# Heads in pairs of column halves in the first branches, and compression products inside the second block's input product

## The chip, the cores and the metric

The kernel runs on eight cores of one Trainium2 chip. Each core has five engines: TensorE (PE, with PEld for its weight loads), VectorE (DVE), ScalarE (ACT), GpSimd (POOL) and SyncE (SP), which here only issues transfers. The metric is the time in device microseconds of the slowest core. Cores don't talk to each other in this kernel.

## The reference, cut to what matters

Two blocks run one behind the other on x of 512 tokens by 1024 channels, all in float32. The first has four attention branches of four heads of 64 channels each; the second an NSA mixer (compressed, selected and window attention), a gated MLP over tokens, and a feed-forward.

```python
# first block (names as in the kernel: fox, moba, sb, swa)
proj = rms_norm(x, norm_gain) @ w_in                 # q, k, v and gate of each branch
p    = softmax(scores)                               # fox, moba; swa with a sink in the sum
a    = exp(log_sigmoid(z) + suffix)                  # sb: no division by a sum
o    = p @ v                                         # per head: 512 x 512 by 512 x 64
y    = concat(o_fox * silu(fg), o_moba * silu(mg), o_sb * silu(sg), o_swa * silu(wg))
x    = x + y @ w_out

# second block
q, k_c, v_c, k_s, v_s, k_w, v_w, gate_logits, u, v = split(rms_norm(x) @ w_in_2)
kc   = gelu((blocks(k_c) + pos_k) @ w1_k) @ w2_k     # blocks of 32 tokens, stride 16: compression
vc   = gelu((blocks(v_c) + pos_v) @ w1_v) @ w2_v
nsa  = g0 * attn(q, kc, vc) + g1 * attn(q, k_s, v_s, chosen) + g2 * attn(q, k_w, v_w)
z_v  = layer_norm(gelu(v)) * ln_g + ln_b
gm   = gelu(u) * (tril(w_s) @ z_v + b_s)
h    = x + rms_norm(concat(nsa, gm) @ w_out_2)
out  = h + rms_norm((silu(g) * up) @ w_down)         # g, up = split(rms_norm(h) @ w_gate_up)
```

## The kernel before, in words

**Stages.** Every core computes the whole first block and the second block's keys and values for all 512 tokens; only then, in the own stage, it treats its own 64 rows (queries, the MLP over tokens, the output product, the feed-forward). The big products are `in1` (8 chunks of columns), `out1` (2 chunks) and `in2` (2 chunks). Each chunk has 8 parts of the contraction times 4 tiles of tokens; one such part of a tile is a **quarter**, three float32r matmuls on the high and low halves of both factors (L1268). RAW holds the weights as loaded, WR their high and low parts, XT those of the activations.

**What sets the order.** All engines follow one list of steps. The branches' steps are placed at numbers of quarters by `PLAN`, held apart by `LAGS` and `follows`, and put between the quarters of in1 and the start of out1. The steps of a head in groups `g` of key tiles: `S` (scores, L1444), softmax by VectorE (L2319) and ScalarE (exponentials, L1934), `T` (transposes of the probabilities, L1463, copied from psum to the one buffer `probT` at L962), `O` (products, L1486). `O` has a tile of probT as stationary operand and [ones | V of the head] as moving one, 128 columns, so the sums of the softmax come out beside the output; VectorE divides them (L2341 to L2345) and writes R2. The sb branch has `Z`, `sp`, `sp_b`, `F` (suffix sums, L1515) and `OS` (products, L1530) in their place. `gates1` is the silu of the gates in R1. `gx` multiplies R2 by R1 (L2138), `xt` transposes the result (L1343), ScalarE copies the high part into XT (L1844) and VectorE subtracts it for the low part (L2200).

**The own stage.** Two lists written by hand give it: one that puts steps at quarters of in2's second chunk and, at 63.5, behind its last quarter, and `OWN_REST` behind that. Steps that matter here: `blocks` (the compression's input, VectorE), `hidden` 0 to 3 (compression products, L1611), `hid_t` (gelu and transposes, L1619), `cmpkv` (L1628, L1631), `so` (scores of the selected keys `slc` or the window `win`, L1660), `to` (transposes of their probabilities, L1671), `oo` (their products, L1684), `sv` (the MLP over tokens, L1695; its `zv` comes from POOL's chain L2582 to L2586, which needs the gains ln_g and ln_b from memory), `cs` (compressed scores, L1639), `out2` (L1720), `gu` and `down` (feed-forward, L1757 and L1782).

**Own weights.** 49 items of 1 MB (some of 0.75) come in one order through 16 slots. SP issues them (L1143), each when its slot is free. Slots 0 to 6 are used in turn; 7 to 12 open one after the other near the end of in2, where RAW and WR are no longer needed (items 13 to 18); 13 to 15 open as the own stage's scores are done (items 23 to 25). Ahead of the fourth late slot, `load_late_smalls` issues seven small transfers: ws_T, ln_g, ln_b, g_ffn twice, the mask and g_mix twice. Items 6 to 9 are the weights of `hidden` 0 to 3.

## Time and profile before

| | |
|---|---|
| median of 3 runs | 525.91 us (524.0 to 527.09) |
| the profiled execution's own time | 529.65 us |
| its span, core 5, the slowest | 527.5 us |
| spans of the eight cores | 514.1 to 527.5 us |
| TensorE busy | 491.2 us, 93% of the span |
| VectorE, ScalarE, GpSimd busy | 236.3, 206.4, 181.8 us |

The profile is one execution of the program on the slowest core. Times are from the span's start. A matmul instruction on 128 by 128 leaves one record or two, so counts of records (x...) can be twice those of instructions. "Idle before" is the time in which an engine did nothing ahead of a group, with what ended it. PEclk is the granted clock of TensorE as a share of 2.4 GHz. In this execution in1 with the branches takes up to 299.6 us, out1 runs to about 340, in2 to 409, the own stage up to the feed-forward to 461.3.

### The profile page before, as it was taken

How to read it: one execution, taken by the hardware profiler on the slowest of the kernel's cores; microseconds unless marked ns; L12 is line 12 of the kernel's file. 1: busy time of each engine (PE TensorE's matmuls, PEld its weight loads, DVE VectorE, ACT ScalarE, POOL GpSimd, SP SyncE). 2: the span in 40 equal slices, each digit the busy share in tenths (PEclk: the TensorE clock that was granted, in tenths of full speed). 3: DMA queues.
4: the chain of work that ended last, by engine and by line, in shares of the span. 5: the costliest groups of instructions: out<-in, count | busy, mean ns of one | idle time of the engine just before them, and what ended most of it. 6: DMA issues, size and time to landing. Idle time of an engine off the chain costs nothing.

```text
span 527.5 us, 7367 instructions; the slowest of 8 cores (514.1 to 527.5 us)
## 1 busy us (share of the span) xinstructions
PE 491.2 (93%) x2772; PEld 363.9 (69%) x2772; DVE 236.3 (45%) x542; ACT 206.4 (39%) x397; POOL 181.8 (34%) x221
## 2 busy tenths in 40 slices
PE   6999989999998899999999999999998777999995
PEld 5869757788766677778778888798578453533331
DVE  1577724534235327888747545151255545100001
ACT  3743244424253216565376642237523633110010
POOL 3869651445422134375522275255130130000000
PEclk9989988999999899999999999999999976999999
DMA  8843797032220021120205719976875899789993
GB/s 210 221 94 112 166 223 169 1 121 80 81 80 1 0 81 46 36 68 13 81 15 189 174 32 340 351 269 163 299 294 160 176 341 390 275 288 278 355 358 152
DMA packets 38094, 89.46 MB, mean 170 GB/s; under 512 B 9077, under 2 KB 19866, under 8 KB 32684
## 3 DMA queue, kind: packets, MB, share of 16 engines
q1 hardware_dynamic: 37236, 86.82, 53.2%
q10 hardware_dynamic: 600, 1.39, 0.9%
q0 software_dynamic: 224, 0.79, 0.5%
q8 instruction: 22, 0.36, 0.3%
q14 instruction: 12, 0.10, 0.0%
HBM read 86.58 MB, written 4.50 MB: 173 GB/s over the span
## 4 chain that ended last, share of the span: by engine, by line
PE 70%; DMA 13%; DVE 8%; ACT 4%; issue 3%; SPq 1%; POOL 0%; DVEq 0%; ACTq 0%
PE psum L1268 36%; DMA RAW<-in_w_in_dram 6%; PE psum L1757 5%; PE psum L1486 5%; DMA own_weights<-in_own_weights_dram 5%; PE psum L1444 3%; PE psum L1463 3%; PE psum L1414 2%; PE psum L1515 2%; PE psum L1720 2%; DMA decay_scratch<-fox_c 2%; PE psum L1568 1%; DMA fox_c<-decay_scratch 1%; PE psum L1782 1%; PE psum L1596 1%
## 5 line engine op out<-in xcount | busy, mean ns | idle before, releaser
L1268 PE MATMUL psum<-WR,XT 128*128 128x512 f32 (+2 forms) x1140 | 272.4, 386 | 2.5 <-POOL WR L2566 2.5
L1268 PEld LDWEIGHTS psum<-WR,XT 128*128 128x128 f32 x1140 | 201.0, 191 | 35.4 <-POOL WR L2566 2.9
L2566 POOL TENSOR_TENSOR WR<-RAW,WR 128x256 fp32r<-128x256 f32 (+2 forms) x192 | 147.9, 799 | 182.5 <-ACT WR L1821 182.4
L1821 ACT ACTIVATE WR<-RAW 128x512 fp32r<-128x512 f32 (+2 forms) x96 | 54.5, 589 | 56.0 <-PE psum L1268 27.1
L2599 POOL TENSOR_TENSOR own_st<-own_st,st 128x1 f32<-128x1 f32 (+1 forms) x5 | 2.9, 579 | 120.1 <-DVE own_st L2168 95.7
L1757 PE MATMUL psum<-own_weights,X 128*64 128x512 f32 (+1 forms) x192 | 38.8, 559 | 0.1
L1934 ACT ACTIVATE prob<-prob,st 128x256 f32<-128x256 f32 (+3 forms) x48 | 23.5, 528 | 36.7 <-DVE st L2319 31.7
L2599 POOL TENSOR_TENSOR st<-st 128x8 f32<-128x8 f32 (+1 forms) x14 | 23.7, 1695 | 29.9 <-DVE st L2244 26.4
L1486 PEld LDWEIGHTS psum<-ones_up,probT 128*128 128x128 f32 x216 | 29.2, 197 | 5.1 <-ACT probT L962 1.7
L1486 PE MATMUL psum<-ones_up,probT 128*128 128x128 f32 x216 | 30.2, 282 | 2.4 <-DVE R L2345 1.9
L1757 PEld LDWEIGHTS psum<-own_weights,X 128*64 128x64 f32 x192 | 13.4, 137 | 22.8 <-issue 22.5
L1463 PE MATMUL psum<-ident_sb,prob 128*128 128x128 f32 x108 | 17.6, 278 | 6.9 <-ACT prob L1934 2.3
L962 ACT ACTIVATE probT<-psum 128x512 f32<-128x512 f32 (+2 forms) x20 | 9.8, 489 | 33.6 <-PE psum L1463 33.5
L1782 PE MATMUL psum<-own_weights,actT 128*64 128x512 f32 x88 | 19.9, 596 | 0.5 <-DMA own_weights<-in_own_weights_dram 0.5
L2200 DVE TENSOR_TENSOR XT<-psum,XT 128x512 fp32r<-128x512 f32 x16 | 10.5, 688 | 20.6 <-ACT XT L1844 20.6
L1463 PEld LDWEIGHTS psum<-ident_sb,prob 128*128 128x128 f32 x108 | 12.4, 141 | 10.4 <-issue 3.1
L2531 DVE SCALAR_TENSOR_TENSOR act_nat<-psum,own_st,gated 128x512 f32<-128x512 f32 (+1 forms) x3 | 2.1, 707 | 38.4 <-ACT gated L2070 38.4
L1955 ACT ACTIVATE probT<-prob 128x512 f32<-128x512 f32 (+1 forms) x12 | 6.6, 558 | 26.6 <-DVE prob L2385 26.5
L962 DVE COPY probT<-psum 128x512 f32<-128x512 f32 x12 | 8.3, 691 | 19.1 <-PE psum L1463 19.1
L1782 PEld LDWEIGHTS psum<-own_weights,actT 128*64 128x64 f32 x88 | 6.0, 137 | 13.1 <-issue 10.8
L1844 ACT ACTIVATE XT<-psum 128x512 fp32r<-128x512 f32 x16 | 8.9, 600 | 14.3 <-PE psum L1343 14.2
L2192 DVE SCALAR_TENSOR_TENSOR XT<-x_T_raw,gain_sb,XT 128x512 fp32r<-128x512 f32 x8 | 7.1, 886 | 15.6 <-ACT XT L1834 15.6
(278 smaller groups left out, 628.6 us busy)
## 6 DMA issues: line engine op xcount, KB each, us to landing
own_weights<-in_own_weights_dram SPq DMA_DIRECT2D x41, 1024.0 KB, 11.2
RAW<-in_w_in_dram SPq DMA_DIRECT2D x7, 1024.0 KB, 6.2
RAW<-in_w_in_dram SPq DMA_DIRECT2D x13, 512.0 KB, 5.0
own_weights<-in_own_weights_dram SPq DMA_DIRECT2D x8, 768.0 KB, 15.2
RAW<-in_w_out_dram SPq DMA_DIRECT2D x4, 1024.0 KB, 5.6
RAW<-in_w_in_dram SPq DMA_DIRECT2D x4, 768.0 KB, 9.4
x_T_raw<-in_x_T_dram SPq DMA_DIRECT2D x8, 256.0 KB, 9.5
x_and_h<-in_x_dram SPq DMA_DIRECT2D x1, 2048.0 KB, 8.5
```

What stands on the lines that cost most here:

```text
L962: (eng.activation(dst, src, ACT.Copy) if eng is nc.scalar else eng.tensor_copy(dst, src)).then_inc(tr_out, 1)
L1268: last = pe.matmul(outp, stationary(x), moving(y), start=start and n == 0, stop=stop and n == 2)
L1414: last = pe.transpose(TR[:, P * q:P * q + P], src, ident[:, :])
L1444: last[e] = pe.matmul(banks[e][:, col:col + m * P], part_of(Q1, name, h + e, x)[:, P * i:P * i + P], part_of(K1, name, h + e, y)[:, P * j: ...
L1463: last = pe.transpose(TR[:, P * q:P * q + P], buf[:, P * q:P * q + P], ident[:, :])
L1486: last = pe.matmul(OB[:, P * i:P * i + P].rearrange("p (x n) -> p x n", x=2), probT[:, at_:at_ + P], ones_and_v(name, h, j + b), start=b = ...
L1757: last = pe.matmul(banks[part_ // 2][OWN * e:OWN * e + OWN, 0:w], X2[:, k // 2, OWN * (k % 2):OWN * (k % 2) + OWN], item[:, w * part_:w * ...
L1782: last = pe.matmul(OB[OWN * c_:OWN * c_ + OWN, :], actT[:, b, OWN * hf:OWN * hf + OWN], item[:, at_:at_ + 512], start=(b, hf) == (0, 0), s ...
L1821: act.activation(WR[:, s % RING, 0, 0:w], RAW[:, g % 2, q, 0:w], ACT.Copy).then_inc(w_hi, 1)
L1934: last = act.activation(buf[:, col:col + m * P], buf[:, col:col + m * P], ACT.Exp, bias=nm[:, sl + n:sl + n + 1], scale=-1.0)
L2566: last = pool.tensor_tensor(WR[:, s % RING, 1, lo:hi], RAW[:, g % 2, q, lo:hi], WR[:, s % RING, 0, lo:hi].bitcast(F32), ALU.subtract)
L2599: pool.tensor_tensor(dst, src, half[:, 0:1].broadcast_to([P, n]) if n > 1 else half[:, 0:1], ALU.pow).then_inc(r_ready, 1)
```

## The change

1. **Pairs of heads.** `O` and `OS` are gone. A step `OP` (name, p) makes the products of heads 2p and 2p+1 together: V of a head (64 columns) is stationary and the transposed probabilities move, head 2p writes psum rows 0 to 63 and head 2p+1 rows 64 to 127, their instructions in turn. The output is transposed already: ScalarE copies it into `OT`. Odd heads have a buffer of their own for transposed probabilities, `probT_odd`. The sums of the softmax come from the exponentials themselves (`accum_out`); VectorE takes their reciprocals once for fox and moba and once for swa, and puts them into the gates R1. For out1 the gates are transposed on TensorE instead of the gated output, VectorE multiplies OT by them, ScalarE copies the high part and VectorE, one tile behind, subtracts it. `T` of an even head waits for the pair before, since it overwrites what the pair reads.
2. **Compression products in in2.** `hidden` 0 to 3 stand at quarters 48, 52, 55 and 58 of in2's second chunk, where they stood behind its end; the scores of the selected keys move by two quarters. `OWN_REST` is in another order: `cmpkv`, `sv` and `cs` earlier, `out2` 0 ahead of the window's transposes.
3. **Slots.** Late slots take items 13, 15, 17, 20, 21, 22, and items 14, 16, 18 and 19 go into the slots that `hidden` 0 to 3 free. The small transfers stay ahead of the fourth late slot, which is now item 20's. The reload of x waits for swa's last pair.

```diff
+NEW_SLOT = {**{i: i for i in range(EARLY_SLOTS)}, 13: 7, 15: 8, 17: 9, 20: 10, 21: 11, 22: 12, 23: 13, 24: 14, 25: 15}
...
-    "fox": (83, 8, 3, 7, 10), "moba": (127, 7, 6, 6, 11), "swa": (232, 5, 1, 5, 10), "qt_sb": (161, 3),
+    "fox": (90, 14, (0, 7, 10), 3, 4, 17), "moba": (152, 12, (0, 3, 9), 3, 4, 15), "swa": (240, 7, (0, 3), 3, 4, 10), "qt_sb": (161, 3),
...
+    if kind == "OP":
+        name, p = at
+        done = ("F", 2 * p + 1, 2) if name == "sb" else ("T", name, 2 * p + 1, 1 if name == "swa" else 2)
+        return [done] + [pair for pair in [pair_before(name, p)] if pair]
...
+    46: [("qt", "slc", 1)],
+    48: [("hidden", 0)],
+    49: [("qt", "slc", 2)],
+    51: [("qt", "slc", 3)],
+    52: [("hidden", 1)],
+    55: [("hidden", 2)],
+    58: [("hidden", 3)],
+    59: [("so", "slc", 0)],
+    61: [("so", "slc", 1), ("coef", "slc", 0)],
...
-    63.5: [("hidden", 0), ("hidden", 1), ("hidden", 2), ("ln_b",), ("coef", "slc", 3)],
+    63.5: [("hid_t",), ("ln_b",), ("coef", "slc", 3)],
...
+                sp.wait_ge(o_in, nth["OP", "swa", 1] + 1)
                 sp.dma_start(x_and_h[:, :, :], x_v).then_inc(s_xa, 16)
...
+                        for g in range(len(plan)):
+                            for i, j, m, col, n in segments(plan, g):
+                                for b in range(m):
+                                    at_ = GROUP_AT[g] + col + b * P
+                                    for h, half_ in halves_:
+                                        last = pe.matmul(half_[:, P * i:P * i + P], v_of(name, h, j + b), transposed(name, h)[:, at_:at_ + P],
+                                                         start=b == 0, stop=b == m - 1)
...
+                elif what == "OP":
+
+                    _, name, p = step
+                    act.wait_ge(o_in, nth[step] + 1)
+                    act.activation(OT[:, 2 * KINDS1[name] + p, :], OB, ACT.Copy).then_inc(o_out, 1)
...
+                            link(dve.reciprocal(rinv1[:, held], sums1[:, held]))
...
+                        dve.wait_ge(xt_in, nth[step] + 1)
+                        dve.tensor_tensor(y_of(t), y_of(t), (MM[i] if kind_ == "mm" else XB[i]).rearrange("p (q n) -> p q n", q=4),
+                                          ALU.mult).then_inc(y_done, 1)
+                        if t:
+                            low_part(("xt", phase, t - 1, hf), y_of(t - 1))
```

The line numbers in the rows below are each kernel's own. On TensorE in the moba branch, before, the products of a group (L1486) follow that group's transposes (L1463), with scores (L1444) and quarters of in1 (L1268) between:

```order
L1444 MATMUL psum<-keys_moba,queries_moba 128x384 x6
L1444 MATMUL psum<-keys_moba,queries_moba 128x128 x6
L1268 MATMUL psum<-WR,XT 128x512 x6
L1486 MATMUL psum<-ones_up,probT 128x128 x4
L1463 MATMUL psum<-ident_sb,prob 128x128 x4
L1268 MATMUL psum<-WR,XT 128x512 x3
L1444 MATMUL psum<-keys_moba,queries_moba 128x256 x6
L1268 MATMUL psum<-WR,XT 128x512 x6
L1486 MATMUL psum<-ones_up,probT 128x128 x4
```

And after, on the same engine in the same branch, where L1453 are the transposes, L1434 the scores, L1258 the quarters and L1478 the products of a pair, 20 of them in one piece:

```order
L1434 MATMUL psum<-keys_moba,queries_moba 128x512 x6
L1404 MATMUL psum<-ident_sb,qk_nat 128x128 x4
L1258 MATMUL psum<-WR,XT 128x512 x3
L1453 MATMUL psum<-ident_sb,prob 128x128 x2
L1258 MATMUL psum<-WR,XT 128x512 x6
L1478 MATMUL psum<-probT,ones_up 64x128
L1478 MATMUL psum<-probT_odd,ones_up 64x128
L1478 MATMUL psum<-probT,ones_up 64x128
L1478 MATMUL psum<-probT_odd,ones_up 64x128
```

The products moved from behind each group to behind the last transposes of an odd head, and come two by two.

On TensorE at the end of in2, before, the scores of the selected keys (L1660) stand among the last quarters, the compression products (L1611) behind them:

```order
L1660 MATMUL psum<-kS_slc,qS 128x512 x2
L1268 MATMUL psum<-WR,XT 128x384 x12
L1660 MATMUL psum<-kS_slc,qS 128x512 x4
L1611 MATMUL psum<-own_weights_148,blocks 64x256 x8
L1611 MATMUL psum<-own_weights_142,blocks 64x256 x8
L1611 MATMUL psum<-own_weights_143,blocks 64x256 x8
L1671 MATMUL psum<-ident_sb,probO 128x128 x4
L1414 MATMUL psum<-ident_sb,k_win 128x128 x2
L1671 MATMUL psum<-ident_sb,probO 128x128 x4
L1611 MATMUL psum<-own_weights_144,blocks 64x256 x8
```

After, they stand among the quarters (L1589; scores are L1638, transposes of probabilities L1649):

```order
L1258 MATMUL psum<-WR,XT 128x384 x9
L1589 MATMUL psum<-own_weights_145,blocks 64x256 x8
L1258 MATMUL psum<-WR,XT 128x384 x9
L1589 MATMUL psum<-own_weights_146,blocks 64x256 x8
L1258 MATMUL psum<-WR,XT 128x384 x3
L1638 MATMUL psum<-kS_slc,qS 128x512 x2
L1258 MATMUL psum<-WR,XT 128x384 x6
L1638 MATMUL psum<-kS_slc,qS 128x512 x2
L1258 MATMUL psum<-WR,XT 128x384 x6
L1638 MATMUL psum<-kS_slc,qS 128x512 x4
L1597 MATMUL psum<-ident_sb,hid_nat 128x128 x2
L1649 MATMUL psum<-ident_sb,probO 128x128 x4
```

What stood between the last scores and their transposes is now ahead of the scores. The piece of TensorE's list that follows, after, reaches `sv` (L1673) seven rows behind the first transposes; before, L1695 stands behind the window's scores and two sets of transposes more:

```order
L1649 MATMUL psum<-ident_sb,probO 128x128 x4
L1404 MATMUL psum<-ident_sb,k_win 128x128 x2
L1649 MATMUL psum<-ident_sb,probO 128x128 x4
L1606 MATMUL psum<-hidT,w2k 128x64 x2
L1609 MATMUL psum<-w2v,hidV 128x64 x4
L1404 MATMUL psum<-ident_sb,k_win 128x128 x2
L1649 MATMUL psum<-ident_sb,probO 128x128 x4
L1673 MATMUL psum<-zv,ws_T 64x64 x8
```

On SP, before, three late items stand ahead of the small transfers, in its queue between in2's end and the own stage:

```order
L1143 DMA own_weights_149<-in_own_weights_dram 128x2048 [waits w_used]
L1143 DMA own_weights_150<-in_own_weights_dram 128x2048 [waits w_used]
L1143 DMA own_weights_151<-in_own_weights_dram 128x2048 [waits w_used]
L1186 DMA ws_T<-in_ws_T_dram 128x512 [waits w_lo,w_used]
L1028 DMA ln_g<-in_gmlp_ln_g_dram 128x512
L1028 DMA ln_b<-in_gmlp_ln_b_dram 128x512
```

After, on SP, these are items 14 to 19 and the small transfers:

```order
L1137 DMA own_weights_150<-in_own_weights_dram 128x2048 [waits own_weights_used]
L1137 DMA own_weights_152<-in_own_weights_dram 128x2048 [waits w_used]
L1137 DMA own_weights_144<-in_own_weights_dram 128x2048 [waits own_weights_used]
L1137 DMA own_weights_153<-in_own_weights_dram 128x2048 [waits w_used]
L1137 DMA own_weights_145<-in_own_weights_dram 128x2048 [waits own_weights_used]
L1137 DMA own_weights_146<-in_own_weights_dram 128x2048 [waits scores_in_psum]
L1180 DMA ws_T<-in_ws_T_dram 128x512 [waits w_lo,w_used]
L1021 DMA ln_g<-in_gmlp_ln_g_dram 128x512
```

Three items more stand ahead of the small transfers, two of them behind compression products that free their slots.

## Rows read from the trace of the kernel before

**Rows 1.** The page: busy time, share of the span and records of each engine

```profile
PE 491.2 (93%) x2772; PEld 363.9 (69%) x2772; DVE 236.3 (45%) x542; ACT 206.4 (39%) x397; POOL 181.8 (34%) x221
```

**Rows 2.** Stretches: length, busy PE, PEld, DVE, ACT, POOL, clock, DMA share, GB/s

```profile
72.00:299.60 227.60, 216.31 (x1292) 174.86 (x1290) 123.49 (x283) 102.49 (x190) 82.73 (x92) 0.98 0.27 76
299.60:344.70 45.10, 44.74 (x216) 37.03 (x214) 16.89 (x23) 15.22 (x27) 22.90 (x30) 1.00 0.71 245
344.70:409.30 64.60, 61.64 (x380) 50.61 (x377) 28.35 (x73) 29.61 (x67) 19.12 (x30) 1.00 0.70 231
409.30:461.30 52.00, 41.27 (x251) 24.72 (x251) 22.79 (x80) 19.98 (x45) 6.48 (x6) 0.84 0.90 297
461.30:528.00 66.70, 60.82 (x299) 21.74 (x299) 4.63 (x8) 6.71 (x12) 1.08 (x2) 0.99 0.84 285
...
423.60:430.50 6.90, 6.90 (x37) 4.68 (x35) 2.09 (x8) 2.65 (x4) 2.83 (x3) 0.54 1.00 331
```

**Rows 3.** Groups: operation, records, busy us and mean ns, idle before and its releaser

```profile
L1486 PE MATMUL psum<-ones_up,probT 128*128 128x128 f32 x216 | 30.2, 282 | 2.4 <-DVE R L2345 1.9 <-ACT probT L962 0.5
L1530 PE MATMUL psum<-ones_up,probT 128*128 128x128 f32 x80 | 9.6, 275 | 0.0
...
L2200 DVE TENSOR_TENSOR XT<-psum,XT 128x512 fp32r<-128x512 f32 x16 | 10.5, 688 | 20.6 <-ACT XT L1844 20.6
```

**Rows 4.** Chain that ended last, moba branch: start, us, engine, line, records

```profile
149.19 0.89 PE psum L1486 x8
```

**Rows 5.** Timeline of PE, steps in column halves: start, us, operation, records, idle before

```profile
450.41 0.66 PE L1651 MATMUL psum<-pcT,vbd 128*64 128x128 f32 x8
...
364.88 3.67 PE L1568 MATMUL psum<-own_weights,XO 128*64 128x256 f32 x32 [0.24 <-issue]
```

**Rows 6.** Waits of PE in 72 to 300: us in total, times, longest

```profile
PE psum L1463 <- ACT prob L1934: 2.3, 1, 2.3
...
PE psum L1463 <- DVE probT L962: 1.6, 2, 0.8
```

**Rows 7.** Timelines of PE and ACT: first scores of a swa pair, its second exponential

```profile
265.33 0.98 PE L1444 MATMUL psum<-keys_swa,queries_swa 64*128 64x256 f32 x12
...
268.02 0.49 ACT L1934 ACTIVATE prob<-prob,st 128x256 f32<-128x256 f32 x1
```

**Rows 8.** Timeline of ACT at in2's start

```profile
339.29 0.53 ACT L1821 ACTIVATE WR<-RAW 128x384 fp32r<-128x384 f32 x1 [9.65 <-DMA RAW<-in_w_in_dram]
```

**Rows 9.** Timeline of PE from in2's second chunk through the own stage

```profile
400.51 0.44 PE L1414 MATMUL psum<-ident_sb,k_nat 128*128 128x128 f32 x2 [1.43 <-DVE kS_slc L2280]
...
409.30 5.40 PE L1611 MATMUL psum<-own_weights,blocks 128*64 128x256 f32 x48 [0.33 <-DVE own_st L2484]
415.87 0.66 PE L1671 MATMUL psum<-ident_sb,probO 128*128 128x128 f32 x4 [1.18 <-ACT V L891]
...
421.69 0.44 PE L1619 MATMUL psum<-ident_sb,hid_nat 128*128 128x128 f32 x2 [1.82 <-DVE kS_win L2280]
423.31 0.44 PE L1414 MATMUL psum<-ident_sb,k_win 128*128 128x128 f32 x2 [1.18 <-DVE hidV L2424]
...
434.50 1.09 PE L1671 MATMUL psum<-ident_sb,probO 128*128 128x128 f32 x4 [1.63 <-ACT probO L2036]
...
436.37 1.12 PE L1695 MATMUL psum<-zv,ws_T 128*64 128x64 f32 x16
```

**Rows 10.** Timeline of POOL: the first and the last instruction of zv's chain

```profile
421.07 1.27 POOL L2582 TENSOR_TENSOR ws_T<-ws_T,ws_mask_sb 128x512 f32<-128x512 f32 x1 [8.09 <-DMA g_mix<-in_norm_mix_post_dram]
...
425.33 1.26 POOL L2586 TENSOR_TENSOR zv<-zv,ln_b 128x512 f32<-128x512 f32 x1
```

**Rows 11.** Transfers issued in 402 to 413 and in 313 to 319: KB, us to landing

```profile
g_mix<-in_norm_mix_post_dram SPq DMA_DIRECT2D x2, 128.0 KB, 8.0
...
fold_sb<-const_fold_dram SPq DMA_DIRECT2D x1, 64.0 KB, 18.1
```

**Rows 12.** Timeline of PE: its only wait for an item in the feed-forward

```profile
520.01 1.94 PE L1782 MATMUL psum<-own_weights,actT 128*64 128x512 f32 x8 [0.50 <-DMA own_weights<-in_own_weights_dram]
```

292 lines of the change are left out of this document (125 added, 167 removed).

## The prediction

> **What bounds the kernel now.** I read the page's busy shares first: TensorE is busy 93% of the span, VectorE 45%, ScalarE 39% [rows 1]. The windows by stage then say where it isn't [rows 2]: in 72 to 299.6 us (in1 with the four branches) it works 216.3 of 227.6 us, in out1 44.7 of 45.1, in in2 61.6 of 64.6, in the own stage up to the feed-forward 41.3 of 52.0 and at a mean clock of 0.84, in the feed-forward nearly all until its last products. So up to 409.3 us only less TensorE work or fewer waits shorten the kernel; from 409.3 to 461.3 chains through other engines and the clock do; behind 461.3 the tail is fixed by its products.
>
> **Part 1, pairs of heads.** Before, the fox, moba and swa products are 108 instructions (two records each) of 128 columns [rows 3]. In the chain four of them take 0.89 us, 0.2225 us each [rows 4], so 24.0 us. The sb ones are 40 instructions of the same shape [rows 3], 8.9 us by that pace. After, 108 instructions stand as 54 pairs with 64 weight columns each. The nearest rows for such a pair: four instructions in column halves (L1651) span 0.66 us, the last one's own length of some 0.27 included [rows 5], so two run every 0.22 us; and 32 records of the 64-column products L1568 take 3.67 us [rows 5]. Price of a pair 0.22 us, 54 x 0.22 = 11.9: 12.1 us saved. The bounds: 0.44 us for a pair if the two did not run side by side (nothing saved), and nothing cheaper than 0.22, since the moving columns are as many as in one old product. The sb products become 8 pairs over 512, 384, 256 and 128 columns, as many moving columns per head pair as ten products of 128 have: 10 x 0.2225 = 2.2 us, twice 4.5 instead of 8.9: 4.4 saved. Together **-16.5 us**, all in the stage that TensorE bounds. Added on TensorE: nothing of size, since the gate transposes in front of out1 only take the place of those of R2.
>
> Each change between whole and half columns may cost something. L1568, the first half-column product behind whole ones, starts after 0.24 us that nothing in the profile explains [rows 5]; eight pairs steps at that price are 1.9 us. I leave it out of the sum (the old paces include such edges elsewhere) and put it into the range. The Trainium skill, TensorEngine Tiling (Array Packing), Key Properties, says that changing the tiling mode drains the TensorE; that speaks against the change, the 0.24 us agrees in sign, and by it the sum would be 1.9 us worse.
>
> **Part 2, the waits in that stage.** TensorE is idle for 11.3 us in 72 to 299.6 [rows 2]. The waits view gives 2.3 of it to one wait for an exponential and 1.6, in two pieces of up to 0.8, to VectorE's copies of transposed tiles [rows 6]; the rest are short ones for probT, R and keys. Those for R and for probT ahead of each head's products go: after, one wait per pair stands behind both heads' transposes. What is new: the transposes of an even head stand three quarters of in1 behind its scores in swa. Such scores end at 266.3 and the even head's second exponential at 268.5 [rows 7], 2.2 us later, and the accumulator reads come on top, while three quarters are 2.1 us: up to 1 us on each of swa's first steps with the copies, 3 in all; fox and moba have 4 to 14 quarters there, and only the alternating copies out of one bank remain, some 2; sb 2. So 7 instead of 11.3: **-4 us** (bounds: 0, and -8 if swa's exponentials keep up).
>
> **Part 3, the start of out1 and in2.** Before, a tile of XT cost a copy by ScalarE and a subtraction of 0.69 us by VectorE [rows 3]. After, VectorE also multiplies the transposed gates in ahead of the copy, another 0.7 us per half tile: the first products of each half wait for one more step, 0.8 and 0.7 us. The reload of x, and RAW of in2 behind it in SP's queue, waits for swa's last pair. ScalarE already waited until 339.3 us for in2's RAW, with 9.65 us of idle before it [rows 8]; TensorE lost little then, and I take 1 us more. **+2.5 us** (bounds 0 and 5).
>
> **Part 4, the own stage.** Four compression products (L1611) move into in2's second chunk. Three of them ran at 409.3 to 414.7, 5.40 us [rows 9]; the fourth, on its own, I take at 1.95. Moving work costs nothing by itself, but what it covered is bare. Terms, by the clock of before:
> - In2's end moves by 5.40 + 1.95 and the edges between whole and half columns, 7.7, plus the wait of the first product for blocks: VectorE makes them in this stretch, and TensorE waited 1.43 us for VectorE at 400.5 already [rows 9]; 1.5. Sum +9.2.
> - The selected scores' first probabilities were there at 415.87, 6.6 us behind the last scores, with 5.4 of it covered and 1.18 waited [rows 9]. It takes as long now, uncovered: the shift of 9.2 stays.
> - The fourth product is gone from behind it: -1.95. The waits around the hidden transposes, one of 1.82 and one of 1.18 with a table load, go: -3.0. The wait of 1.63 for the window probabilities ahead of sv [rows 9] stands behind the stall that comes now: -1.6. Sum so far +2.65.
> - **sv.** It needs POOL's chain, which starts when g_mix and the five transfers ahead of it landed (421.07) and takes 5.5 us, to 426.6 [rows 10]; TensorE used it at 436.4 [rows 9]. After, sv is some 4.6 us behind the first transposes, by the durations of the seven rows between: 415.9 + 9.2 + 4.6 = 429.7. And the small transfers stand behind items 14 to 19 in SP's queue, where items 13 to 15 alone stand close ahead of them now. Now their landing took 8.0 us from issue; the nearest row for 64 KB behind five items is 18.1 us [rows 11]. Issued at some 413.7, landed at 431.8, chain done at 437.3: a wait of 7.5 us. +7.5 (bounds 0 and 12).
> - In 423.6 to 430.5 the clock was 0.54 after a stretch of waits [rows 2], a loss of 6.9 x 0.46 = 3.2 us. With a wait of 7.5 us it will fall again, so I keep the loss.
> - The window scores' softmax and its transposes get the 7.5 us as cover: the 4.9 us of idle not named above (52.0 - 41.3 = 10.7, less 1.18, 1.82, 1.18 and 1.63) go: -4.9.
> Sum **+5.3 us** (2.65 + 7.5 - 4.9) (bounds -2.5 and +12). The feed-forward's items: SP's next late item waits for the window scores, which come later, so the queue is idle longer; but behind 461.3 TensorE only once waits for an item, 0.50 us [rows 12], and the tail's 60.8 us of products in 66.7 [rows 2] just moves with its start. 0, at worst +4.
>
> **The sum** against the profiled execution's own 529.65 us (span 527.5 and 2.15 around it): 529.65 - 16.5 - 4 + 2.5 + 5.3 = 516.95. That execution is 3.74 us above the median of the three runs, 525.91: 516.95 - 3.74 = **513.2**, I say 513.
>
> **Rivals.**
> - *The small transfers come in time* (24%): queues share the engines better than the 18.1 us row says. For it: they took 8.0 us now. Then sv doesn't wait, the clock stays up (-3.2) and the 4.9 us of other idle stays: 513.2 - 7.5 - 3.2 + 4.9 = about 507.
> - *The own stage suffers more* (13%): stall of 12 us, the feed-forward starved by items issued late (+4), a drain at each pair: 513.2 + 4.5 + 4 + 2 = 524 at most; about 521.
> - *Softmax becomes the bound, slower* (7%): even and odd head must both be transposed before any product, and each of 32 transposes waits for its exponentials or for the copy of the one before. At the 1 us that Part 2 gives swa's steps, that is 32 us instead of 7: 513.2 + 25 = 538. It decides from 0.6 us per transpose (20 us, 13 more than in the sum), where 513.2 meets 525.9. Against it: VectorE and ScalarE are busy half of that stage (123.5 and 102.5 of 227.6) [rows 2].
> - *The change doesn't do what it says, slower* (4%): the halves don't run side by side, a pair costs 0.44. Then Part 1 is 0: 513.2 + 16.5 = 530. Against it the L1651 row.
> The forecast has 52%: 510 to 518 by itself.
>
> **Numbers.** The range reaches from 504 (the first rival with the better bound of the waits) to 522 (the second). About 0.5% (2.6 us: below 523.3 or above 528.5) is what a measurement can tell from no change. Faster: 52 + 24 + most of 13, 0.84, less a little for what I have not seen, 0.82; same: the end of the second rival, 0.07; slower 0.11.
>
> **What would show it.** Right: pairs (L1478) with 0.22 us per pair; TensorE busy some 17 us less in the stage up to out1, idle of about 7; out1's first product near 280 instead of 299.6; the sv products with a wait of 5 to 10 us on POOL; from the end of in2 to the feed-forward 47 to 50 us where 52.0 stand now [rows 2] (52 - 9.2 + 5.3 = 48). Wrong: a pair above 0.3 us; waits on ScalarE's exponentials of over 10 us together in swa; sv with no wait; or an item late in the feed-forward.

## The result, and the profile after

The changed kernel is slower by 0.6%: ratio to before 1.0061, 95% interval 1.0040 to 1.0081, some 3 us. A gain of 13 us was forecast. Some executions of any kernel here run disturbed, at a lower clock on one die or both, so ratios are taken from the others, which are called comparable below; the medians of all 21 runs each, 531.84 and 527.09 us, have disturbed ones in them. The profiled execution took 530.06 us, its slowest core 528.3 us.

Cores differ by up to 14.5 us in one execution, so stages are best compared by their length on each core, as the median of the eight. The bounds are the starts of TensorE's big products in the trace. In1 starts with its first one, so the microseconds ahead of it are left out; "feed-forward" goes from the first product of `gu` to the last one of `down`. The transposes for in2 stand between out1's last products, so a wait for them counts in out1's second chunk:

| stage | before | after | pairs only | products moved only |
|---|---|---|---|---|
| in1 with the branches | 285.5 | 274.0 | 274.3 | 286.5 |
| out1, first chunk | 23.7 | 25.2 | 25.2 | 23.7 |
| out1, second chunk | 24.1 | 29.5 | 29.2 | 24.2 |
| in2, first chunk | 36.2 | 36.2 | 36.2 | 36.2 |
| in2, second chunk | 23.9 | 34.6 | 24.0 | 35.2 |
| own stage up to `gu` | 52.5 | 50.1 | 52.9 | 48.6 |
| feed-forward | 60.3 | 59.8 | 59.6 | 60.4 |

So the 11.5 us that in1 gives are more than lost again: 6.9 in out1, and 10.7 less 2.4 in in2's second chunk and the own stage.

The page after, beside [rows 1]: busy time, share of the span and records.

```profile
span 528.3 us, 7297 instructions; the slowest of 8 cores (513.8 to 528.3 us)
PE 476.0 (90%) x2724; PEld 342.5 (65%) x2724; DVE 232.8 (44%) x521; ACT 212.6 (40%) x451; POOL 181.1 (34%) x221
```

TensorE works 15.2 us less than before, and the span doesn't shorten: all of it became idle time. The windows say where, on core 6. The stretches end as in [rows 2] at out1's start, in2's end and the feed-forward. The border 330.9 is the end of TensorE's wait for in2's transposes; the point that [rows 2] took, ahead of the last 12 records of out1, is 336.7 here.

```profile
72.00:284.00 212.00, 198.72 (x1240) 151.53 (x1238) 116.94 (x256) 109.04 (x243) 81.60 (x91) 0.98 0.23 66
284.00:330.90 46.90, 41.66 (x194) 33.67 (x192) 18.35 (x27) 16.22 (x28) 20.65 (x27) 0.98 0.88 267
330.90:410.70 79.80, 75.63 (x460) 59.72 (x461) 29.17 (x73) 30.66 (x70) 21.34 (x34) 0.97 0.70 240
410.70:463.10 52.40, 33.15 (x190) 21.30 (x188) 23.20 (x83) 17.73 (x43) 6.46 (x6) 0.74 0.71 244
```

Idle of TensorE, length less busy: 13.3 us where 11.3 stood, 5.2 in out1 (5.3 up to 336.7) where 0.4 stood, 19.2 in the own stage where 10.7 stood, at a clock of 0.74 where it was 0.84.

**The pairs.** The groups of the pairs' products, beside [rows 3], and one pairs step in the chain, beside [rows 4]:

```profile
L1478 PE MATMUL psum<-probT,ones_up 128*64 128x128 f32 x108 | 13.1, 275 | 0.0
L1478 PE MATMUL psum<-probT_odd,ones_up 128*64 128x128 f32 x108 | 13.1, 275 | 0.0
```

```profile
271.02 1.68 PE psum L1478 x28
```

28 records are 14 instructions, 7 pairs: 0.24 us a pair with the edges of the step in it; 0.22 was forecast without them. Counted from one TensorE instruction's start to the next on core 0, the branches' products take 17.4 us where they took 33.0: 15.6 us saved, and 16.5 were forecast.

**The waits in in1**, beside [rows 6]: us in total, times, longest.

```profile
PE psum L1453 <- DVE keys_sb L2275: 4.3, 3, 1.7
PE psum L1507 <- DVE keys_swa L2275: 3.5, 2, 2.9
PE psum L1453 <- ACT probT L961: 1.6, 2, 0.8
PE psum L1453 <- ACT prob L1915: 1.0, 1, 1.0
```

The longest are not the softmax's but those of a psum bank: transposes and sb's `F` wait until VectorE has read the transposed keys of another branch out of the same bank. All waits of in1 sum to 14.3 us on core 0, where before had 12.1. The longest one, 2.9 us, stands on every core, and what comes behind it differs. TensorE on core 6, its clock there, and TensorE on core 0:

```profile
237.36 1.22 PE L1507 MATMUL psum<-soft_parts,suffix_sb 128*128 128x512 f32 x2 [2.89 <-DVE keys_swa L2275]
...
239.76 3.98 PE L1258 MATMUL psum<-WR,XT 128*128 128x512 f32 x9
```

```profile
237.30:244.10 6.80, 6.74 (x21) 5.74 (x22) 2.01 (x4) 3.35 (x5) 0.25 (x1) 0.55 0.48 156
```

```profile
234.94 0.73 PE L1507 MATMUL psum<-soft_parts,suffix_sb 128*128 128x512 f32 x2 [2.88 <-DVE keys_swa L2275]
...
236.27 2.29 PE L1258 MATMUL psum<-WR,XT 128*128 128x512 f32 x9
```

Behind the same wait the granted clock was 0.55 on core 6, so near the lower of TensorE's two levels, 1.2 and 2.4 GHz, and the same 9 records took 3.98 us instead of 2.29. The clock fell there on five of the eight cores. Before the change no core waits longer than 0.8 us between sb's first and last step, and the clock there was 1.00 on all eight.

**Out1 and in2's start.** ScalarE's timeline in out1's first chunk, then at in2's start (beside [rows 8]), and TensorE's there:

```profile
293.15 0.63 ACT L1826 ACTIVATE XT<-OT 128x512 fp32r<-128x512 f32 x1 [2.29 <-DVE OT L2210]
293.69 0.62 ACT L1799 ACTIVATE WR<-RAW 128x512 fp32r<-128x512 f32 x1
295.51 0.63 ACT L1826 ACTIVATE XT<-OT 128x512 fp32r<-128x512 f32 x1 [1.21 <-DVE OT L2210]
296.98 0.63 ACT L1826 ACTIVATE XT<-OT 128x512 fp32r<-128x512 f32 x1 [0.83 <-DVE OT L2210]
298.18 0.63 ACT L1826 ACTIVATE XT<-OT 128x512 fp32r<-128x512 f32 x1 [0.57 <-DVE OT L2210]
298.72 0.62 ACT L1799 ACTIVATE WR<-RAW 128x512 fp32r<-128x512 f32 x1
...
329.14 0.52 ACT L1799 ACTIVATE WR<-RAW 128x384 fp32r<-128x384 f32 x1 [13.69 <-DMA RAW<-in_w_in_dram]
```

```profile
330.93 1.11 PE L1333 MATMUL psum<-ident_sb,R 128*128 128x128 f32 x4 [4.41 <-DVE XT L2109]
331.69 4.82 PE L1258 MATMUL psum<-WR,XT 128*128 128x512 f32 x12
```

Each copy of a tile waits for VectorE's multiplication by the gates (L2210), and the conversion of the weights (L1799) stands in ScalarE's queue behind those copies: five us pass between two conversions. At in2's start ScalarE waits for RAW and its copies of XT behind that conversion, and TensorE 4.41 us for them; the 12 records behind that wait take 4.82 us, where 12 took 3.00 before. SP's timeline:

```profile
284.13 0.37 SPq L1113 DMA_DIRECT2D x_and_h<-in_x_dram  x1
...
297.92 3.31 SPq L1047 DMA_DIRECT2D RAW<-in_w_out_dram  x2
301.35 3.29 SPq L1137 DMA_DIRECT2D own_weights<-in_own_weights_dram  x5
...
313.87 6.84 SPq L1047 DMA_DIRECT2D RAW<-in_w_in_dram  x2
```

x's reload goes out with out1's start (284), where it went out 15 us ahead of it before. Behind it stand RAW's halves, five items, in2's RAW. In the median of the cores, counted from out1's start, the last piece of out1's weights goes out after 16.9 us (13.0 before) and in2's first RAW after 28.0 (20.7 before).

**In2's second chunk and the own stage**, beside [rows 9]:

```profile
392.15 1.95 PE L1589 MATMUL psum<-own_weights,blocks 128*64 128x256 f32 x16 [2.46 <-issue]
...
417.74 1.11 PE L1649 MATMUL psum<-ident_sb,probO 128*128 128x128 f32 x4 [6.66 <-ACT V L892]
...
431.98 1.12 PE L1673 MATMUL psum<-zv,ws_T 128*64 128x64 f32 x16 [9.46 <-POOL zv L2578]
```

The first compression product waits 2.46 us. The profile names no releaser, but VectorE's last piece of `blocks` ended 0.1 us ahead of it:

```profile
391.49 0.56 DVE L2398 TENSOR_TENSOR blocks<-cmpT,st 128x248 f32<-128x248 f32 x1
```

The bare softmax costs 6.66; `sv` waits 9.46 us on this core and 6.9 in the median of the eight (3.4 to 9.5). On core 1 the same first product finds a lower clock; the mean granted clock of the stretch is 0.76, part of it at 1.2 and part at 2.4 GHz:

```profile
388.97 3.22 PE L1589 MATMUL psum<-own_weights,blocks 128*64 128x256 f32 x16 [2.45 <-issue]
```

```profile
389.00:396.00 7.00, 7.00 (x38) 4.91 (x40) 1.06 (x3) 0.77 (x2) 0.00 (x0) 0.76 0.14 16
```

TensorE had waited 2.45 us just before. The Trainium skill, TensorE: Matmul & The Clock Gate, What's actually happening, says that a TensorE without work falls to half its clock; this row agrees in the level and in the wait ahead of it, which the fall made dearer by 1.3 us (3.22 less 1.95). On four of the eight cores the product took 2.49 to 3.23 us behind the same wait, on the other four 1.95.

POOL's chain and the small transfers, beside [rows 10] and [rows 11]:

```profile
426.33 1.26 POOL L2574 TENSOR_TENSOR ws_T<-ws_T,ws_mask_sb 128x512 f32<-128x512 f32 x1 [11.46 <-DMA g_mix<-in_norm_mix_post_dram]
```

```profile
g_mix<-in_norm_mix_post_dram SPq DMA_DIRECT2D x2, 128.0 KB, 11.6
```

### The profile page after: what moved, and what is told of

The parts are those of the page before. It is cut to its first block, busy times and chain, and to the rows that moved or that the text cites. A ratio compares the mean times of both kernels' runs of the same rounds, so it can differ in the third digit from the quotient of the medians.

```text
span 528.3 us, 7297 instructions; the slowest of 8 cores (513.8 to 528.3 us)
## 1 busy us (share of the span) xinstructions
PE 476.0 (90%) x2724; PEld 342.5 (65%) x2724; DVE 232.8 (44%) x521; ACT 212.6 (40%) x451; POOL 181.1 (34%) x221
## 4 chain that ended last, share of the span: by engine, by line
PE 67%; DMA 12%; DVE 7%; ACT 4%; SPq 4%; issue 3%; POOL 2%; DVEq 0%; ACTq 0%
PE psum L1258 32%; PE psum L1735 7%; DMA RAW<-in_w_in_dram 5%; PE psum L1760 4%; PE psum L1434 2%; PE psum L1478 2%; DMA g_mix<-in_norm_mix_post_dram 2%; PE psum L1507 2%; PE psum L1453 2%; PE psum L1404 2%; DMA decay_scratch<-fox_c 2%; DMA RAW<-in_w_out_dram 2%; SPq L1125 2%; PE psum L1589 1%; PE psum L1546 1%
## 5 line engine op out<-in xcount | busy, mean ns | idle before, releaser
L1258 PE MATMUL psum<-WR,XT 128*128 128x512 f32 (+2 forms) x1140 | 273.2, 387 | 1.9 <-POOL WR L2558 1.0
L1258 PEld LDWEIGHTS psum<-WR,XT 128*128 128x128 f32 x1140 | 200.9, 191 | 39.0 <-issue 4.0
L1799 ACT ACTIVATE WR<-RAW 128x512 fp32r<-128x512 f32 (+2 forms) x96 | 54.5, 587 | 53.2 <-DMA RAW<-in_w_in_dram 23.5
L1915 ACT ACTIVATE prob<-prob,st 128x256 f32<-128x256 f32 (+3 forms) x48 | 25.2, 526 | 30.7 <-DVE st L2334 21.8
L2591 POOL TENSOR_TENSOR st<-st 128x8 f32<-128x8 f32 (+1 forms) x14 | 23.8, 1696 | 22.6 <-DVE st L2257 19.2
L1735 PEld LDWEIGHTS psum<-own_weights,X 128*64 128x64 f32 x192 | 13.4, 137 | 22.8 <-issue 22.5
L1453 PE MATMUL psum<-ident_sb,prob 128*128 128x128 f32 x108 | 17.8, 280 | 7.7 <-DVE keys_sb L2275 4.3
L1453 PEld LDWEIGHTS psum<-ident_sb,prob 128*128 128x128 f32 x108 | 12.2, 140 | 15.9 <-DVE keys_sb L2275 5.6
L2109 DVE TENSOR_TENSOR XT<-psum,XT 128x512 fp32r<-128x512 f32 x8 | 5.4, 690 | 24.2 <-ACT XT L1826 24.2
L1649 PE MATMUL psum<-ident_sb,probO 128*128 128x128 f32 x32 | 7.2, 369 | 8.5 <-ACT V L892 6.7
L2263 DVE TENSOR_TENSOR qk_nat<-qk_nat,st 128x512 f32<-128x512 f32 x12 | 10.5, 874 | 7.6 <-POOL st L2591 7.6
L1333 PE MATMUL psum<-ident_sb,R 128*128 128x128 f32 x64 | 9.2, 283 | 5.0 <-DVE XT L2109 4.4
L2194 DVE SCALAR_TENSOR_TENSOR XT<-x_T_raw,gain_sb,XT 128x512 fp32r<-128x512 f32 x8 | 7.1, 888 | 14.7 <-ACT XT L1812 14.7
L1478 PE MATMUL psum<-probT,ones_up 128*64 128x128 f32 x108 | 13.1, 275 | 0.0
L1478 PE MATMUL psum<-probT_odd,ones_up 128*64 128x128 f32 x108 | 13.1, 275 | 0.0
L1478 PEld LDWEIGHTS psum<-probT,ones_up 128*64 128x64 f32 x108 | 11.6, 137 | 2.0 <-issue 2.0
```

The source lines that it names most:

```text
L1258: last = pe.matmul(outp, stationary(x), moving(y), start=start and n == 0, stop=stop and n == 2)
L1453: last = pe.transpose(TR[:, P * q:P * q + P], buf[:, P * q:P * q + P], ident[:, :])
L1478: last = pe.matmul(half_[:, P * i:P * i + P], v_of(name, h, j + b), transposed(name, h)[:, at_:at_ + P], start=b == 0, stop=b == m - 1)
L1735: last = pe.matmul(banks[part_ // 2][OWN * e:OWN * e + OWN, 0:w], X2[:, k // 2, OWN * (k % 2):OWN * (k % 2) + OWN], item[:, w * part_:w * ...
L1799: act.activation(WR[:, s % RING, 0, 0:w], RAW[:, g % 2, q, 0:w], ACT.Copy).then_inc(w_hi, 1)
L1915: last = act.activation(buf[:, col:col + m * P], buf[:, col:col + m * P], ACT.Exp, bias=nm[:, sl + n:sl + n + 1], scale=-1.0, accum_out=su ...
```

## The experiments

**The two parts apart.** `pairs_only` is the changed kernel with the own stage's two lists and the slots of before; `products_moved_only` is the kernel before with those of after.

```diff
-NEW_SLOT = {**{i: i for i in range(EARLY_SLOTS)}, 13: 7, 15: 8, 17: 9, 20: 10, 21: 11, 22: 12, 23: 13, 24: 14, 25: 15}
+NEW_SLOT = {**{i: i for i in range(EARLY_SLOTS)}, 13: 7, 14: 8, 15: 9, 16: 10, 17: 11, 18: 12, 23: 13, 24: 14, 25: 15}
...
```

> The pairs of heads without the second part: order of the own stage, compression products and slots as before. Theory (the two parts have opposite signs): in1 is 11 to 12 us shorter as in the changed kernel, 5 to 6 us of it are lost between out1's second chunk and in2's start, the rest is as before: 520 to 523 us against 527.1, ratio 0.988 to 0.992. Rival (the pairs themselves bring nothing that lasts, since the transfers for in2 set its start): ratio 0.997 to 1.003.

> The second part without the pairs: compression products in in2's second chunk, the new order of the own stage, the new slots. Theory: in2's second chunk 10 to 11 us longer, the own stage up to the feed-forward only 1 to 2 us shorter, a stall of 4 to 10 us ahead of the sv products: 534 to 537 us, ratio 1.013 to 1.019. Rival (the own stage gets back what in2 loses, and the changed kernel is slow for another reason): ratio 0.997 to 1.005.

Measured: pairs 0.9897 (0.9859 to 0.9935), products moved 1.0186 (1.0133 to 1.0240). The parts have opposite signs, their product is 1.008, and in the table above each stage of the whole is within 1.5 us of that of the part that touches it: the two hardly meet.

**The late small transfers.**

```diff
-                if late == 3:
+                if i == 17:
                     load_late_smalls()
```

> The changed kernel with the seven small transfers ahead of items 17 to 19 in SP's queue instead of behind them. Theory (zv is late since the small transfers stand behind items that are still on their way): g_mix lands some 4 us sooner, at about 8 us from its issue instead of 12.4, the wait ahead of sv is 3 to 4 us shorter, the kernel 2 to 4 us faster than the changed one. Rival (the small transfers can't be issued before WR's last low part and take as long wherever they stand): wait and time as in the changed kernel, within 1 us.

> The changed kernel with the small transfers ahead of items 17 to 19 alone, timed once more since its first runs left one comparable time, 519.63 us, more than the 2 to 4 us that were expected. Theory (besides 6 us of wait for sv, the half clock behind it and the late order of the window's steps go): 519 to 523 us, ratio 0.986 to 0.993. Rival (the first run was a lucky one): 526 to 529, ratio about 1.00.

`smalls_ahead` left one comparable time, 519.63 us; the second occasion gave 0.9929 (0.9887 to 0.9971), against 1.0061. SP's timeline on core 2 of the first, and TensorE's at `sv`:

```profile
400.40 0.33 SPq L1180 DMA_DIRECT2D ws_T<-in_ws_T_dram  x1
...
404.42 1.34 SPq L1175 DMA_DIRECT2D g_mix<-in_norm_mix_post_dram  x2
```

```profile
422.36 0.69 PE L1673 MATMUL psum<-zv,ws_T 128*64 128x64 f32 x16
```

The first small transfer went out 9.1 us ahead of the last scores of the selected keys (409.49), where it went out 0.2 us behind them in the changed kernel (409.96 and 409.77), since ahead of item 17 SP had only the first compression products to wait for. I had expected 4 us. The wait at `sv` is gone, and the own stage takes 41.0 to 41.4 us instead of 50.1: 9 us for a wait of 6.9. The rest fits the clock behind that wait: the products L1673 take 0.69 us instead of 1.12, L1662 1.95 instead of 3.06. The feed-forward gives 1.3 to 1.7 us of it back (61.1 and 61.5 for 59.8), so 7 to 8 us of the 9 arrive; the ratios (1.0061 and 0.9929) say 7. To tell the queue from SP's own waits:

```diff
                 elif late < LATE_SLOTS:
 
+                    if late == 3:
+                        load_late_smalls()
                     sp.wait_ge(w_used, min(first["in2", 1] + 2 * late + 2, n_slots))
...
-                if late == 3:
-                    load_late_smalls()
                 load_item(i)
```

> The changed kernel with the small transfers at their place, behind item 19, but ahead of SP's wait for the last of WR's slots, which is meant for item 20 alone. It tells apart what made them late. Theory A (SP stood at item 19, which waits for the last compression product, and at that wait): they go out at about 406.6 on the clock of the changed kernel's profile instead of 410.0, and g_mix lands 3 to 4 us sooner: wait ahead of sv 3 to 4 us shorter, ratio to before about 0.998 to 1.002. Theory B (the items ahead of them in the queue): issue to landing stays 12 us and the gain is under 1 us, ratio about 1.006.

1.0076 (1.0050 to 1.0102), so no gain in time; the wait at `sv` is 5.7 us in the median instead of 6.9. On core 0 the first small transfer went out at 404.9, 3.2 us ahead of the last scores (408.07), so 3.4 us sooner than in the changed kernel, as theory A had it; and g_mix took 11.1 us to land, as theory B had it:

```profile
408.93 1.31 SPq L1175 DMA_DIRECT2D g_mix<-in_norm_mix_post_dram  x2
```

```profile
g_mix<-in_norm_mix_post_dram SPq DMA_DIRECT2D x2, 128.0 KB, 11.1
```

The medians of the eight cores for g_mix, in us, with the issue of its first and the landing of its second half counted from the last scores of the selected keys:

| kernel | issued | items under way then | first half took | landed |
|---|---|---|---|---|
| before | +3.3 | 0 | 5.7 | +10.6 |
| after | +3.7 | 0 to 2 | 8.3 | +14.5 |
| smalls_before_wait | +0.8 | 2 | 10.8 | +12.9 |
| smalls_ahead | -5.3 | 0 or 1 | 7.1 | +3.7 |

(The profiled execution of `smalls_before_wait` took 538.5 us; its cores 4 to 7, at clocks of 0.96 to 0.98, have 10.3 and +12.3.) So neither theory alone: going out 2.9 us sooner brought the landing only 1.6 us forward, since two items were still on their way on every core. Of the 10.8 us by which g_mix was there sooner in `smalls_ahead`, some 9 are SP's waits at the items ahead, for the compression products, and the rest the items under way. The prediction had only the second. The Trainium skill, DMA: Bandwidth & Descriptors, Queues, rings and completion order, says that each DMA engine consumes a queue's descriptors in ring order; the longer landing behind more items fits that.

**What the moved products are worth then.** `products_moved_only` with the small transfers ahead of item 17.

> The second part alone, with the small transfers ahead of items 17 to 19. Theory (all that the moved products lose against before is the late small transfers; the products in in2 and the shorter own stage cancel): within 0.5% of before, 525 to 529 us, ratio 0.998 to 1.006, against 1.0186 without this. Rival (moving the products costs by itself, since the softmax of the selected scores is bare): ratio above 1.01.

1.0108 (1.0063 to 1.0153), so the rival holds by the ratio: 0.8% of the 1.9% come back. By stages in2's second chunk is at +11.4 us (35.3) and the own stage at -9.7 (42.8 us): 1.7 us over, less than the 5.7 us of the ratio, whose comparable times scatter from 527.6 to 534.6. Either way the move gains nothing: the products' own 7.5 us, the wait of 2.46 for blocks and the edges stand in in2, and what they covered is bare.

**In2's start: what stands in the queue.** The changed kernel with the five first items behind in2's first RAW half:

```diff
-                index["in2", 0, 0]: [load_first_items],
+                index["in2", 0, 1]: [load_first_items],
```

> The changed kernel with the five first items of own weights issued behind in2's first RAW half instead of ahead of it. Theory (in2 starts late since its RAW stands behind 5 MB of items, landed 329.1, TensorE waits 4.4 us in core 6): RAW lands by some 320, the wait at in2's start goes, 3 to 5 us faster than the changed kernel. Rival (VectorE's and ScalarE's steps on XT set it, not the transfer): no change, the wait stays over 3 us.

1.0162 (1.0111 to 1.0213), slower. Out1's second chunk is 23.6 us (29.5), the wait is gone as expected, but in2's first chunk is 44.6 (41.4 to 52.2) instead of 36.2: the stores of h stand behind the items now, and the gather of the own rows goes out 14.8 us behind in2's start instead of 6.5. TensorE waits for those rows on each core, 3.2 to 6.9 us (the profiled execution took 547.95 us). Core 1:

```profile
345.89 1.01 PE L1520 MATMUL psum<-ident_sb,h_chunk 128*128 128x128 f32 x4 [3.24 <-issue]
```

**In2's start: when the chain begins.** swa's odd heads get a buffer where sb's dead queries lie, so x's reload needs no wait for the last pair:

```diff
+        odd_swa = at("probT_odd_swa", 161, [1280])
-            return probT_odd if h % 2 else probT
+            return (odd_swa if name == "swa" else probT_odd) if h % 2 else probT
 ...
                 sp.wait_ge(sc_in, nth["S", "swa", 3, 1] + 1)
-                sp.wait_ge(o_in, nth["OP", "swa", 1] + 1)
                 sp.dma_start(x_and_h[:, :, :], x_v).then_inc(s_xa, 16)
```

> Pairs only, and swa's odd heads get a buffer of their own for transposed probabilities in the place of the dead queries of sb, so that x's reload (first of the chain of transfers up to in2's weights) no longer waits for swa's last pair but for its last scores, as before the change. Theory (that wait starts the chain late, and the chain of some 10 MB sets in2's start): x is issued some 10 us sooner, the wait of 2 to 4 us at in2's start goes, out1's second chunk takes 23.7 to 26 us up to in2 instead of 29.6: 516 to 518 us, ratio 0.980 to 0.984. Rival (the chain is set by the rate and by what stands between, RAW's ring above all, not by when it starts): as pairs only, 0.99.

> pairs_x_early once more beside them, as their base: ratio 0.9855 as before, 0.982 to 0.989.

0.9855 (0.9805 to 0.9906), and on another occasion 0.9935 (0.9912 to 0.9957): the intervals miss each other by little, and the ratios are 0.8% apart, so differences of that size between occasions say nothing here. By stages both agree: out1's second chunk 26.6 and 26.4 us instead of 29.2. Half of that chunk's loss comes back, not all.

> pairs_x_early, and the six small transfers of compression weights and positions, on which SP spends 10 to 12 us between x's reload and RAW's next half, only behind the stores of h in in2. Theory (they hold RAW and the items behind them, and so in2's start): RAW for in2 lands 5 to 7 us sooner, no wait at in2's start, up to 3 us faster than pairs_x_early: 516 to 518 us, ratio 0.979 to 0.983. Rival (the rate of the 10 MB sets it): as pairs_x_early, 0.985.

Six small transfers moved out of that chain, behind the stores of h: 1.0002 (0.9984 to 1.0020). Out1's second chunk doesn't change (26.9), and in2's first takes 43.4 us. The gather of the own rows goes out no later than in `pairs_x_early` (6.3 and 6.6 us behind in2's start). What comes late is the next RAW, 8.8 us behind in2's start instead of 1.7, since the six now stand ahead of it; ScalarE waits for it, with the copies of the own rows (XO) behind its conversions, and TensorE for those. SP, ScalarE and TensorE, core 1:

```profile
340.61 1.58 SPq L1114 DMA_DIRECT2D w2k<-in_cmp_w_k_dram  x2
...
347.92 2.72 SPq L1044 DMA_DIRECT2D RAW<-in_w_in_dram  x1
```

```profile
358.44 0.94 ACT L1798 ACTIVATE WR<-RAW 128x384 fp32r<-128x384 f32 x2 [6.04 <-DMA RAW<-in_w_in_dram]
```

```profile
360.46 1.12 PE L1519 MATMUL psum<-ident_sb,h_chunk 128*128 128x128 f32 x4 [6.08 <-ACT XO L1967]
```

**In2's start: the multiplication ahead of the copies.** On top of `pairs_x_early`; nearly all of the gating is left out, so that only its time goes:

```diff
-                        dve.tensor_tensor(y_of(t), y_of(t), (MM[i] if kind_ == "mm" else XB[i]).rearrange("p (q n) -> p q n", q=4),
+                        part = (slice(None), slice(0, 1), slice(0, 2))
+                        dve.tensor_tensor(y_of(t)[part], y_of(t)[part], (MM[i] if kind_ == "mm" else XB[i]).rearrange("p (q n) -> p q n", q=4)[part],
                                           ALU.mult).then_inc(y_done, 1)
```

> pairs_x_early with the multiplication of the transposed gates cut down to two columns of one of its four rows (the gating is left out but for that), so that its 0.7 us ahead of ScalarE's copy of each tile of XT go, and nothing else. Theory A (ScalarE's conversions of WR stand in its queue behind copies that wait for that multiplication; RAW's half is free later, and all transfers behind it): the second half of out1's second chunk of weights is issued 3 to 6 us sooner than 20 us after out1's start, in2 starts 2 to 4 us sooner, ratio 0.977 to 0.981. Theory B (rate of the transfers): in2's start moves by at most the 1.4 us that out1's first chunk gets shorter, ratio 0.983 to 0.986.

> pairs_x_early with only three of the five first items ahead of in2's first RAW half, the other two behind it. If in2's start hangs on what stands ahead of RAW in the queue: RAW lands some 6 us sooner, the start is 1 to 3 us sooner, ratio 0.980 to 0.983. Rival (as with all five moved, the stores of h and the gather behind them come late and take it back): ratio 0.985 or above.

`gating_cut`: 0.9826 (0.9804 to 0.9848), 1.1% below `pairs_x_early` of the same occasion (0.9935). Out1's chunks are 23.7 and 25.0 us, by 1.5 and 1.4 us shorter than with the gating: theory A, though its bracket for the ratio was set from the other base. Of the 6.5 us that the pairs lose in out1 (54.3 against 47.8), 2.7 are the late reload (54.3 to 51.6), 2.9 the multiplication (to 48.7), 0.9 is left. The multiplication's 2.9 have two halves. The 1.5 of the first chunk are its plain price, waits of TensorE for tiles. The 1.4 of the second come through the transfers: in the median of the cores the last piece of out1's weights goes out 13.9 us behind out1's start instead of 16.9, and in2's first RAW after 20.7 us, as before the change, instead of 23.0. ScalarE's timeline on core 4:

```profile
293.29 0.63 ACT L1822 ACTIVATE XT<-OT 128x512 fp32r<-128x512 f32 x1 [1.38 <-DVE OT L2207]
294.18 1.30 ACT L1822 ACTIVATE XT<-OT 128x512 fp32r<-128x512 f32 x2 [0.26 <-DVE OT L2207]
295.38 1.14 ACT L1795 ACTIVATE WR<-RAW 128x512 fp32r<-128x512 f32 x2
```

`three_items_first`: 0.9840 (0.9821 to 0.9858), 1% below its base too. Out1's second chunk is 23.6 us as before the change, in2's first 37.7 (36.2): two items can go behind RAW, five can't. This is the best version here that computes the whole: 517.33 us against 525.65.

**The psum bank in in1.** On top of `pairs_x_early`, the transposes of sb's queries and keys one quarter later:

```diff
-"qt_sb": (161, 3),
+"qt_sb": (162, 3),
```

> As pairs_x_early, and the transposes of sb's queries and keys one quarter of in1 later, so that two quarters instead of one lie between each of them and the next transposes of moba's probabilities, which share one psum bank. Theory (the three waits of 1.6, 1.7 and 1.0 us for VectorE's keys are new in the pairs' order and come from that bank): they fall to below 1.5 us together, 2 to 3 us faster than pairs_x_early, ratio 0.975 to 0.979. Rival (VectorE is behind anyway, and the wait turns up at the next step): within 1 us of pairs_x_early.

Two comparable times, 519.48 and 519.85 us, as `pairs_x_early` (517.61 to 520.21), and in1 274.7 us in both: the rival. The waits of the first row changed places:

```profile
PE psum L1400 <- ACT probT_odd L958: 2.7, 2, 2.0
...
PE psum L1449 <- DVE keys_sb L2271: 0.6, 2, 0.3
```

**Both parts with the remedies.** All three have x early and the small transfers ahead of item 17; the second also the six transfers moved, the third also two items behind RAW:

> The whole changed kernel with x's reload early as in pairs_x_early and the small transfers ahead of items 17 to 19. Theory: against the changed kernel 4 to 5 us at in2's start and 7 to 9 us ahead of sv: 515 to 519 us, ratio 0.979 to 0.986, so no better than the pairs alone with x early. Rival (the moved compression products do pay once their stall is gone): below 513 us, ratio under 0.976.

> both_x_smalls with the same move of the six small transfers. Theory: as pairs_x_small2, 516 to 518 us, ratio 0.979 to 0.983, since the two parts of the change no longer meet in the transfers. Rival: the compression weights' positions now come late for the products in in2's second chunk, and the kernel is slower than both_x_smalls (0.9867).

> both_three_items once more, since its runs gave no comparison. Theory as there: ratio 0.981 to 0.987, as the pairs alone with the same remedy (0.984). Rival: below 0.980.

0.9867 (0.9818 to 0.9917), 1.0018 (0.9988 to 1.0047) and 0.9916 (0.9886 to 0.9945). None beats the pairs alone with the same remedy (0.9855 or 0.9935; 1.0002; 0.9840). The first two stood beside theirs on the same occasion and tie with them. The third did not: an earlier timing of it and of `three_items_first` side by side (`both_three_items`, `three_items_first_2`) gave no comparison. By stages it has 35.4 us in in2's second chunk and 42.8 in the own stage, 78.2 together; the pairs alone have 23.9 and 53.4, 77.3. Besides, in2's first chunk took 40.2 us in it and 37.7 with the pairs alone; that this comes from the second part isn't shown, since `both_three_items` had 37.7 there too.

## Why the prediction was wrong

By its own steps, with the medians of the stages (forecast, then measured). The pairs and their waits: -20.5, -11.5. Out1 up to in2: +2.5, +6.9. In2's second chunk: +9.2, +10.7. The own stage: -3.9, -2.4. The feed-forward: 0, -0.5. Sum: -12.7, +3.2.

1. **Part 1 held**, 15.6 of 16.5 us. The rival that the halves don't run side by side is out. A step of seven pairs took 1.68 us instead of 7 x 0.22 = 1.54, so what its edges cost is 0.14 us a step, not 0.24.
2. **Part 2 failed, in sign**: -4 forecast, +2.2 measured on core 0. Its waits for softmax came out no larger than forecast (the waits for ScalarE's prob, probT and st sum to 3.7 us on core 6, where 7 us of waits in all were to stay), and the rival that softmax becomes the bound is out. What it left out is the bank that the transposes of probabilities share with those of queries and keys: the new plan puts transposes closer behind the latter, and waits for VectorE's copies out of it (4.3 us for sb's keys, 3.5 for swa's, where 1.5 and 1.2 stood) took the place of those removed. Of the longest, 2.9 us, some 1.1 would stand without the bank too: VectorE ends `soft_parts`, which `F` reads as well, at 235.61 (1.91 us from 233.70), and TensorE was free at 234.47. [rows 6] had a sign of it, 1.6 us for VectorE's copies of that bank, and I took these for waits that go. `pairs_x_qt` shows that one step's place doesn't mend it. On core 0 the sum closes: 15.6 less 2.2 is 13.4, and in1 is 13.3 us shorter there. The median core gains 11.5, 1.9 less, and the traces show where that fits: waits are longer by 2.7 us in the median instead of 2.2, and behind the wait of 2.9 us the clock fell on five of eight cores, which cost core 6 about 2.8 us (237.36 to 243.59, where core 0 took 3.45). The prediction had no term for a clock lost in in1.
3. **Part 3 was mis-sized**, +2.5 for +6.9, and its mechanism had a link missing. The extra 0.7 us per tile was priced once, at TensorE, and that price came true: 1.5 forecast, and 1.5 in the first chunk by `gating_cut`. But ScalarE's copies stand ahead of its conversions of weights, and these free RAW for the transfers, which costs another 1.4. The late reload, with the transfers behind it, costs 2.7 where 1 was taken. [rows 8] showed 9.65 us of waiting for RAW with TensorE hardly touched; I read it as slack, and it was slack used up: when out1 comes 11 us sooner and the transfers don't, TensorE is next in line. A wait of 4.41 us there took the clock down as well (4.82 us for 12 records, 3.00 before).
4. **Part 4**: the two large terms came out, one of them by luck. The bare softmax is the good one: 6.6 forecast, measured 6.66. The wait at `sv` is the lucky one, 7.5 forecast, 6.9 measured. Two errors cancel in it. The prediction issued g_mix at 413.7, and by its own shift of 9.2 the last scores come at 417.1, so 3.4 us ahead of them; the issue came 3.7 us behind them, held by SP's waits. And it took the row of 18.1 us for the landing, where 8.3 is the median (at most 12.4). Landed: 14.7 us behind the last scores by the forecast, 14.5 measured. Too low were the wait for blocks, 2.46 for 1.5 and 1.3 us of clock behind it on some cores, and the own stage gave back 2.4 us, not 3.9. The rival that the small transfers come in time did not hold for this kernel; when they were made to (`smalls_ahead`), its gain came, 9 us in the own stage, and even so the move pays nothing.
5. **The frame.** The sum started from core 5, where out1 starts at 299.6 and one exponential is waited for 2.3 us; the median core has 292.4, and core 0 waits 1.3 us there. Its g_mix took 8.0 us to land, the median core's 5.7 and 6.5. A term read from the slowest core alone was partly that core's own.

Most misses went the same way: a term was taken as a gain, or as nothing, because a row showed little or no wait of TensorE there. The range ended at 522, while the bounds of Parts 2 to 4, all at their worse ends, reach 526 (529.65 - 16.5 + 0 + 5 + 12 - 3.74): it left no room for three terms that miss the same way.

What stays open: 0.9 us of out1's loss; in1's fallen clock, which the traces show but no run removed; and why the ratio of the second part alone with its remedy (1.0108, 5.7 us) is above the stages' 1.7 us.

## What to carry to other kernels

When a stage bound by one engine gets shorter, list what its end used to wait for with slack (transfers, conversions in another engine's queue) and subtract the gain from each slack before counting it. An operation put ahead of a copy is to be priced for all that stands behind that copy on its engine, down to the buffers that it frees. And small transfers that a later chain needs belong ahead of bulk ones in the same queue: here that alone was worth 9 us of a stage and 1.3% of the whole. And a wait of 2.5 to 4.5 us of TensorE is to be priced with the clock that may fall behind it.

## What the runs showed that was not expected

- A transfer of 128 KB took 10.8 us in the median to land with two items of 1 MB under way ahead of it in the same queue, and 5.7 with none.
- A wait of 2.46 us was followed by a lower clock on four of the eight cores (the product behind it took 2.49 to 3.23 us, and 1.95 on the others), and on 47 of 64 in the eight profiles of comparable executions that have it; one of 2.9 us in in1 on five of eight.
- In1 took 274.0 to 276.2 us in the median in every kernel with the pairs (but for 282.5 in `three_items_first_2`, which left no comparison) and 285.5 to 286.5 without, while the cores of one execution differ by 14 us: lengths of stages are a finer measure here than the time of the slowest core.
